# Mixture-of-experts step: gate and up weights with eight neighbouring rows per partition

## The diff under test

Row 8p+k of gate and up (and of the router's weights) goes to partition p as its k-th row, where it was row 128k+p. A partition so receives 8 KB of one matrix from one stretch of DRAM, and the set holds all of gate ahead of all of up, where they were side by side in each unit. The matmul's moving operand takes 256 columns of gate and 256 of up, 2048 columns apart (`gate_up_of`). Units are rounded in the order 0, 4, 1, 5, ... (`GATE_UP`), which has row k of both matrices ready in turn. The token rows are stored with their columns in the matching order: `mixer_in` reads the residual row with a step of eight elements and writes in order, and scale and shift are put in that order once for the prompt and once for the samples, with two copies each (`bcast`). The down weights are loaded as before.

```diff
--- before.py
+++ after.py
@@ -45,6 +45,8 @@
 NORD = NE + 1
 UG, UD = KD, KE * D // 512
 UW = UG + UD
+GATE_UP = [g * (UG // 2) + u for u in range(UG // 2) for g in range(2)]
+DOWN = list(range(UG, UW))
 FB = 4
 SBLK = 16
 CREP = NE * EB // 16
@@ -261,7 +263,7 @@
         sp.dma_start(vecs[16:24, :], a["g_mix"].rearrange("o (r p) -> (o r) p", p=P)).then_inc(S["small_in"], 16)
         sp.dma_start(dwr[0:TAPS, :], a["w_dw"][0]).then_inc(S["small_in"], 16)
         sp.dma_start(router_b[:], a["b_router"].to_broadcast([P, NE])).then_inc(S["small_in"], 16)
-        sp.dma_start(w_router[:], a["w_router"][0].rearrange("(k p) n -> p k n", p=P)).then_inc(S["small_in"], 16)
+        sp.dma_start(w_router[:], a["w_router"][0].rearrange("(p k) n -> p k n", k=KD)).then_inc(S["small_in"], 16)
         sp.dma_start(w_pool[:], a["w_pool"][0].rearrange("g c d -> c g d")).then_inc(S["small_in"], 16)
 
         def load_x(s, j):
@@ -274,12 +276,12 @@
                 load_x(s, j)
 
         shared = [a["ws_gate"][0], a["ws_up"][0], a["ws_down"][0]]
-        stage_gu = stage.rearrange("p (s u) (g n) -> p s u g n", s=2, g=2)
+        stage_gu = stage.rearrange("p (s u) n -> p s (u n)", s=2)[:, :, 0:UG * 512].rearrange("p s (g k n) -> p s g k n", g=2, k=KD)
         stage_d = stage.rearrange("p (s u) n -> p s (u n)", s=2)[:, :, UG * 512:]
 
         def load_w(set_, gate, up, down):
-            sp.dma_start(stage_gu[:, set_, 0:UG, 0, :], gate.rearrange("(k p) n -> p k n", p=P)).then_inc(S["w_landed"], 16)
-            sp.dma_start(stage_gu[:, set_, 0:UG, 1, :], up.rearrange("(k p) n -> p k n", p=P)).then_inc(S["w_landed"], 16)
+            sp.dma_start(stage_gu[:, set_, 0], gate.rearrange("(p k) n -> p k n", k=KD)).then_inc(S["w_landed"], 16)
+            sp.dma_start(stage_gu[:, set_, 1], up.rearrange("(p k) n -> p k n", k=KD)).then_inc(S["w_landed"], 16)
             sp.dma_start(stage_d[:, set_].rearrange("p (k n) -> p k n", k=KE), down.rearrange("(k p) n -> p k n", p=P)).then_inc(S["w_landed"], 16)
 
         def expert(e):
@@ -796,13 +798,13 @@
         landed = Goal(act, "act_landed", 3 * 48, 48)
         front_stored(act)
         act.wait_ge(S["w_landed"], 48)
-        round_w(0, range(UG))
+        round_w(0, GATE_UP)
         gx(0)
-        round_w(0, range(UG, UW))
+        round_w(0, DOWN)
         silu(0, 0)
         gx(1)
         act.wait_ge(S["w_landed"], 96)
-        round_w(1, range(UG))
+        round_w(1, GATE_UP)
         ht(0)
 
         def turn(q):
@@ -815,13 +817,13 @@
                 goes_on = act.value_load(btab[0:1, 4, ds(b, 1)], min_val=0, max_val=1)
                 with act.If(begins > 0):
                     landed.wait(S["w_landed"])
-                    round_w(sn, range(UG))
+                    round_w(sn, GATE_UP)
                 act.wait_ge(S["o_filled"], b)
                 wait(act, S["scatb"], 16 * (b - 2))
                 A.copy(ob[1 - j][:, 0:512], mx[0][:]).then_inc(S["o_act"], 1)
                 ht(b)
                 with act.If(goes_on > 0):
-                    round_w(sn, range(UG, UW))
+                    round_w(sn, DOWN)
 
         turn(0)
         with act.Fori(0, (MAXB - 1) // 2) as q:
@@ -932,7 +934,7 @@
             if not first:
                 dve.wait_ge(S["h2_st"], 16 * i)
                 dve.wait_ge(S["h_filled"], 2 * i)
-            chain(V.scalar_tensor_tensor(h2[0:nt, :], x1b[0:nt, :], st[0:nt, 10:11], A2b[0:nt, :], ALU.mult, ALU.mult))
+            chain(V.scalar_tensor_tensor(by_chunk(h2, nt, True), by_chunk(x1b, nt, False), st[0:nt, 10:11], by_chunk(A2b, nt, True), ALU.mult, ALU.mult))
             V.tensor_tensor(h2[0:nt, :], h2[0:nt, :], B2b[0:nt, :], ALU.add).then_inc(S["h2_ready"], 1)
 
         def route(lg, tiles=TPS, nt=P):
@@ -1022,6 +1024,7 @@
                 conv(s - 1, kind == "second")
             if has_post:
                 if kind == "second":
+                    dve.wait_ge(S["bc_in"], 64)
                     bcast(h2)
                     dve.wait_ge(S["zero_st"], 32)
                 for j in range(TPS):
@@ -1035,10 +1038,16 @@
                         slots(s - 2)
                 ti.step(TPS)
 
-        def bcast(gain, nt=P, sem_=None):
-
-            dve.wait_ge(S["bc_in"], 64)
+        def by_chunk(t, nt, is_by_chunk):
+
+            return t[0:nt, :].rearrange("t (k p) -> t k p" if is_by_chunk else "t (p k) -> t k p", k=KD)
+
+        def bcast(gain, nt=P):
+
             chain(V.scalar_tensor_tensor(A2b[0:nt, :], A2b[0:nt, :], 1.0, gain[0:nt, :], ALU.add, ALU.mult))
+            for t in (A2b, B2b):
+                chain(V.tensor_copy(by_chunk(gain, nt, True), by_chunk(t, nt, False)))
+                chain(V.tensor_copy(t[0:nt, :], gain[0:nt, :]))
 
         for j in range(TPS):
             xn_ms(j)
@@ -1083,7 +1092,7 @@
         last.then_inc(S["sm_y"], 1)
         dve.wait_ge(S["smod_in"], 48)
         dve.wait_ge(S["xin_in"][1], 16 * (NSUP + 1))
-        chain(V.scalar_tensor_tensor(A2b[0:NS, :], A2b[0:NS, :], 1.0, xin[1][0:NS, :], ALU.add, ALU.mult))
+        bcast(xin[1], NS)
         norm(NTILE, NS)
         route(NTILE)
         residual(NTILE, False, NS)
@@ -1159,22 +1168,22 @@
 
         def rest_w(sn, units):
 
-            for u in units:
+            for i, u in enumerate(units):
                 if isinstance(sn, int):
-                    dve.wait_ge(S["w_hi"], UW * sn + u + 1)
+                    dve.wait_ge(S["w_hi"], UW * sn + (u if u >= UG else i) + 1)
                 else:
                     rounded.wait(S["w_hi"])
                 at = ds(sn * UW + u, 1)
                 V.tensor_tensor(wl[:, at, :], stage[:, at, :], wh[:, at, :].bitcast(F32), ALU.subtract).then_inc(S["w_lo"], 1)
 
         front_stored(dve)
-        rest_w(0, range(UG))
+        rest_w(0, GATE_UP)
         gx(0)
-        rest_w(0, range(UG, UW))
+        rest_w(0, DOWN)
         dve.wait_ge(S["table_in"], 16)
         hidden(0, 0)
         gx(1)
-        rest_w(1, range(UG))
+        rest_w(1, GATE_UP)
         ht(0)
 
         def turn(q):
@@ -1187,13 +1196,13 @@
                 begins = dve.value_load(btab[0:1, 3, ds(b, 1)], min_val=0, max_val=1)
                 goes_on = dve.value_load(btab[0:1, 4, ds(b, 1)], min_val=0, max_val=1)
                 with dve.If(begins > 0):
-                    rest_w(sn, range(UG))
+                    rest_w(sn, GATE_UP)
                 dve.wait_ge(S["o_filled"], b)
                 wait(dve, S["scatb"], 16 * (b - 2))
                 V.tensor_copy(ob[1 - j][:, 512:1024], mx[1][:]).then_inc(S["o_dve"], 1)
                 ht(b)
                 with dve.If(goes_on > 0):
-                    rest_w(sn, range(UG, UW))
+                    rest_w(sn, DOWN)
 
         turn(0)
         with dve.Fori(0, (MAXB - 1) // 2) as q:
@@ -1468,6 +1477,10 @@
         def unit(sl, u):
             return [t[:, ds(sl * UW + u, 1), :].rearrange("p s n -> p (s n)") for t in (wh, wl)]
 
+        def gate_up_of(sl, k):
+
+            return [t[:, ds(sl * UW, UG), :].rearrange("p (g u) (h n) -> p g (u h) n", g=2, h=2)[:, :, k, :] for t in (wh, wl)]
+
         def gx(b, j, n):
 
             pe.wait_ge(S["gath"][j], n)
@@ -1490,7 +1503,7 @@
             wait(pe, S["hh_ready"], b - 1)
             for k in range(0, KD, 2):
                 pe.wait_ge(S["w_lo"], o * UW + k + 2)
-                last = split_mm(zb[j][:], [((xh[:, i, :], xl[:, i, :]), unit(sl, i)) for i in (k, k + 1)], k == 0, k == KD - 2)
+                last = split_mm(zb[j][:].rearrange("p (g n) -> p g n", g=2), [((xh[:, i, :], xl[:, i, :]), gate_up_of(sl, i)) for i in (k, k + 1)], k == 0, k == KD - 2)
             last.then_inc(S["gu_filled"], 1)
 
         def down(b):
```

## The computation

```python
h2 = modulate(rms_norm(x, g_ffn), sh2, sc2)     # h * (1 + scale) + shift
hf = h2.reshape(B * L, D)                       # D = 1024
idx, wts = route(hf, w_router, b_router)        # sigmoid(hf @ w_router), 8 of 64
...
def one_block(args):                            # 128 tokens of one expert
    tok_b, gate_b, e = args
    xb = xpad[tok_b]
    hb = jax.nn.silu(xb @ w_gate[e]) * (xb @ w_up[e])   # (1024, 256) each
    return (hb @ w_down[e]) * gate_b[:, None]           # (256, 1024)
...
shared = (jax.nn.silu(hf @ ws_gate) * (hf @ ws_up)) @ ws_down
x = x + g2[:, None, :] * (routed + shared).reshape(B, L, D)
```

## Where the time went without the edit

| what | us |
|---|---|
| median of 3 runs | 3222.57 (3219.03 to 3225.24) |
| span of the profiled execution | 3224.1 |
| TensorE matmul busy | 2685.4 (83%) |
| VectorE busy | 1778.0 (55%) |
| GpSimd busy | 1147.3 (36%) |
| ScalarE busy | 1058.2 (33%) |
| TensorE busy from 1900 to 2500 us | 552.55 of 600 |

### Profiler output for the unedited kernel

The page is one execution under the profiler, slowest core; times in us unless marked ns, Lnnn a source line. Parts: engine busy times, 40 slices in busy tenths (PEclk is TensorE's granted clock), DMA queues, the critical chain, the costliest instruction groups (busy, mean ns, idle before and its releaser), DMA issues.

```text
span 3224.1 us, 56738 instructions
## 1 busy us (share of the span) xinstructions
PE 2685.4 (83%) x11753; PEld 2015.7 (63%) x11754; DVE 1778.0 (55%) x3601; ACT 1058.2 (33%) x2213; POOL 1147.3 (36%) x1173
## 2 busy tenths in 40 slices
PE   6897787778777839999999998989999999999940
PEld 1174564555565517877777777777777777777730
DVE  1034785785677754355554466565645544445558
ACT  1022212112111213244443355454534443344411
POOL 0025525644753342323233322223332232232337
PEclk9998898898887769999999999999999999999975
DMA  7751001001000306567776688888887677667665
GB/s 267 294 228 43 30 33 53 20 33 59 7 33 33 121 16 191 116 193 226 220 214 181 187 253 245 230 254 241 252 225 217 194 211 207 182 177 195 174 177 203
DMA packets 255795, 518.50 MB, mean 161 GB/s; under 512 B 18222, under 2 KB 154375, under 8 KB 255588
## 3 DMA queue, kind: packets, MB, share of 16 engines
q1 hardware_dynamic: 199108, 327.34, 29.4%
q0 software_dynamic: 56624, 190.48, 24.7%
HBM read 386.48 MB, written 131.99 MB: 161 GB/s over the span
## 4 chain that ended last, share of the span: by engine, by line
PE 53%; POOL 15%; DMA 12%; issue 10%; DVE 5%; ACT 3%; ACTq 1%; DVEq 1%; POOLq 1%; SPq 0%
PE zb L1465 22%; PE mx L1465 11%; PE zb L1299 7%; POOL b_av L501 7%; DMA b_xg<-hf_d,b_gidx 5%; PE tp L1478 4%; POOL list_d L511 4%; DMA acc_d<-b_ob,b_sidx 3%; PE mx L1321 3%; PE zb L1263 2%; DMA b_big<-in_w_ada 2%; PE zb L1414 1%; ACT b_wh L794 1%; DVE b_wl L1168 1%; POOL b_pa L484 1%
## 5 line engine op out<-in xcount | busy, mean ns | idle before, releaser
L595 POOL DMA_INDIRECT acc_d<-b_ob,b_sidx x180 | 310.8, 1727 | 1067.2 <-DVE b_ob L1193 556.4
L1465 PE MATMUL zb<-b_wh,b_xh 128*128 x1448 | 589.7, 407 | 53.3 <-issue 33.8
L1465 PE MATMUL zb<-b_wh,b_xl 128*128 x1448 | 572.8, 396 | 0.0
L1465 PE MATMUL zb<-b_wl,b_xh 128*128 x1448 | 572.2, 395 | 0.0
L1168 DVE TENSOR_TENSOR b_wl<-b_win,b_wh (+1 forms) x780 | 481.3, 687 | 132.1 <-ACT b_wh L794 131.8
L794 ACT CAST b_wh<-b_win (+1 forms) x780 | 419.8, 621 | 147.0 <-issue 113.3
L1299 PE MATMUL zb<-b_hT,b_win 128*128 128x256 f32 x1536 | 364.9, 402 | 95.6 <-ACT b_sgt L671 94.6
L1299 PEld LDWEIGHTS zb<-b_hT,b_win 128*128 128x128 f32 x1536 | 310.7, 204 | 149.0 <-ACT b_sgt L671 97.4
L903 DVE SCALAR_TENSOR_TENSOR b_y<-b_a_buf,b_wdw,b_y 128x256 f32<-128x256 f32 x960 | 380.7, 481 | 0.0
L1465 PEld LDWEIGHTS zb<-b_wh,b_xh 128*128 128x128 f32 x1448 | 273.5, 189 | 131.3 <-issue 72.6
L1145 DVE SCALAR_TENSOR_TENSOR b_hh<-b_sgx,b_lt,zb 128x256 f32<-128x256 f32 x181 | 86.9, 480 | 477.7 <-ACT b_sgx L779 476.5
(11 more groups left out here) (242 smaller groups left out, 3211.8 us busy)
## 6 DMA issues: line engine op xcount, KB each, us to landing
b_win<-in_w_gate SPq DMA_DIRECT2D x64, 1024.0 KB, 6.3
b_win<-in_w_up SPq DMA_DIRECT2D x64, 1024.0 KB, 12.4
b_win<-in_w_down SPq DMA_DIRECT2D x64, 1024.0 KB, 14.5
b_big<-in_w_ada SPq DMA_DIRECT2D x12, 2048.0 KB, 9.0
acc_d<-b_x1b SPq DMA_DIRECT2D x1, 9216.0 KB, 35.0
b_xin<-in_x_prompt SPq DMA_DIRECT2D x16, 512.0 KB, 3.2
b_big<-in_w_ada_final SPq DMA_DIRECT2D x4, 2048.0 KB, 8.1
b_xres<-in_x_prompt SPq DMA_DIRECT2D x16, 512.0 KB
```

The source lines that it names most:

```text
L595: G.indirect_dma_start(acc_d, bass.IndirectOffsetOnAxis(ap=sidx[1 - j][:, 0:1], axis=0), ob[1 - j][:], None, compute_op=ALU.add).then_inc( ...
L1465: last = M.matmul(o, lhs, rhs, start=(first and n == 0), stop=(final and n == len(terms) - 1))
```

## On the chip

New time over old: 1.0333, so slower.

With gate and up in pieces of 8 KB the kernel takes 3329.87 us (median of 4 runs, 3327.77 to 3337.2) against 3222.7 us for the kernel before: ratio 1.0333, 95% interval 1.032 to 1.0347. It became 107 us slower.

A forecast was written before the change was run, and what follows sets the result against it. The prediction took TensorE as nearly always at work in the expert stage, so only transfer-bound waits and some issue gaps could be won. Sum: 3222.6 - 25 + 10 (copies in the front) = 3208 us, between 3165 and 3245.

The forecast's parts named there:

- get free engines earlier: Expert stage: gathers of token rows beside a gate and up load (median 5.7 us) would find DMA engines free sooner.
- half of the 40.8 us of transfer-bound waits: TensorE's expert-stage waits, 25.7 us for gathered rows and 15.1 us for the rest of the weights; half would go.
- 5 us of gaps: Small "issue" gaps of TensorE behind the transfer-bound waits in the expert stage; 5 us would go, part of -25 us.
- The 15.1 us that the sum also called transfer-bound: TensorE's expert-stage waits for the rounded-off rest of the weights, counted within the 40.8 us of which half would go.
- larger pieces save a sixth of the gate and up time: Weight transfers in the expert stage: 8 KB instead of 1 KB pieces would save an estimated sixth of that time.
- a load lands some 2 us sooner: Expert stage: a 3 MB weight load that lands in 14.5 us would come some 2 us sooner.
- the bytes and the matmuls stay the same: Matmuls, roundings and bytes moved were claimed to stay as they are.
- the eight added copies of 1024 columns: Front, on VectorE: four chained copies, twice, at about 1.28 us each, adding 10 us.
- the affine operation with a strided operand, taken as unchanged: Front, on VectorE: the strided read of the residual row would cost little if run at about 1.28 us.
- 0.27 to slower by over 0.2%: Whole kernel: chance 0.27 for slower by over 0.2%, beside 0.53 for faster by over 0.2% and 0.2 for within.

## Looking back

### Why the prediction was wrong

The prediction was 3208 us, with 3165 to 3245 as its range; the kernel took 3329.87 us, against 3222.7 before.

**Main cause.** Gate and up in 8 KB pieces delay the gathers of token rows that fly beside them, and TensorE waits for those gathers. A gather issued within 4 us behind the gate load of an expert took 9.3 us before and 10.9 us after (medians), every other one 5.2 us in both. That this is the cause is shown twice. With everything else of the change kept and only the pieces cut to 1 KB, the kernel took 3207.5 us, with 2 KB 3230.5, with 4 KB 3287.4, with 8 KB 3329.9. And with each gather issued one block earlier, so that TensorE waits for none, the changed kernel took 3147.1 us and the old one 3147.5 us: a difference of 107 us became 0.4 us, within the scatter of the runs.

**The step that failed** is the one that said that gathers beside the load "get free engines earlier", so that half of the 40.8 us of transfer-bound waits and 5 us of gaps would go: -25 us. The waits for gathered rows instead rose from 25.7 to 64.6 us, and the gaps ahead of the down product from 34.8 to 64.8 us. The cheaper weight transfers did not leave the engines free for the gather. In the pair of flights looked at, the weight queue moved more bytes while the gather flew, 2.79 MB instead of 1.88 MB beside the same 1.05 MB, in 65.6% of the engines' time instead of 61.1%, and the gather took 10.8 us instead of 9.6. The 15.1 us that the sum also called transfer-bound are a wait for VectorE's rest of the weights; they became 12.0 us. The flight of the gathers beside a load grows at each step of the piece size, from 8.5 us with 1 KB to 9.0, 10.1 and 10.9 us with 8 KB. How an engine divides its time between the two queues is not shown.

**What held.** That larger pieces save a sixth of the gate and up time, an estimate for which no row of before gives a source: the weight queue took 41.6% of the engines' time for 83.56 MB before and 34.5% for 79.41 MB after, 13% less for a megabyte. With the piece size alone changed (40.5% for 83.74 MB with 1 KB) it is 10% less; if all of that is laid to the two thirds of the bytes that are gate and up, it is 15% of their time, near the sixth. That saving was real and worth next to nothing: TensorE's wait for the rest of the weights fell by 3 us. That a load lands some 2 us sooner is not shown for 8 KB, where the view of the trace gives no landing; with 4 KB pieces its last third landed 13.3 us after its issue instead of 14.5. That the bytes and the matmuls stay the same held too: the median matmul is 395 ns in both. And the front costs some 7 us (the expert stage starts at 1223.6 instead of 1216.6 us) where 10 were forecast, though not by the terms forecast: the eight added copies of 1024 columns take 0.7 to 1.4 us, 7.6 us in all instead of 10, while the affine operation with a strided operand, taken as unchanged, went from 1.28 to 2.07 us, seventeen times. That is some 21 us more of VectorE's work for 7 us of time, so the front did not hang on VectorE throughout.

**What made it 107 us.** The prediction gave 0.27 to slower by over 0.2%, and its range ended at 3245 us. The gathers beside a load took 1.6 us longer in the median, and on the 22 that TensorE waited for before that would be 35 us, a third of the loss. The rest is gathers that had not been waited for, and what follows a late gather. TensorE's wait is the tail of the gather, so 1.6 us more on a flight is a large part of a wait of up to 5 us, and waits that were nothing become something (22 before, 31 after). Behind a late gather come up to 2.4 us of a second gap, and then the lower clock: the granted clock from 1900 to 2500 us fell from 0.99 to 0.95, and a matmul of the down product at a granted clock of 0.50 starts 0.43 us after the last instead of 0.23. Of the 94.9 us that the expert stage grew, the waits in TensorE's list make 53 (110 to 163 us in all); the down product's matmuls are busy 44.7 us longer in sum (920.7 against 876.0), which by the distances of their starts is some 37 us. Together that is 90 of the 94.9 us.

**A clue that stood in the profile of before.** The chain of waits ran 5% of its length through the gather, and three of its gathers between 1949 and 2137 us took 9.0 to 9.6 us against a median of 5.7. The last of them had been issued about 2 us after the gate load of the next expert (2126.70 and 2124.61 us). The gathers that matter are just those that fly beside a load: all 22 that TensorE waited for had been issued 1.1 to 2.4 us behind one. The median gather says nothing of them.

That gather and load meet is no accident, in the stretch looked at. The buffer of the gather was free at 2112.8 us, but GpSimd had the gather in line behind a scatter that waited 10.02 us for VectorE, busy with the new expert's weights until 2120.8 us. And the load of the next expert starts when VectorE has split the last unit of the set that it goes into, at 2124.2 us; SyncE waited for VectorE before each of the 61 loads. The same run of VectorE's work so sets off both (SyncE's waits from 1400 to 3050 us, then GpSimd's timeline, in the kernel before):

```profile
SPq L398 <- DVE b_wl L1168: 1470.4, 61, 157.2
2122.36 3.31 POOL L595 DMA_INDIRECT acc_d<-b_ob,b_sidx  x1 [10.02 <-DVE b_ob L1193]
2126.70 0.99 POOL L556 DMA_INDIRECT b_xg<-hf_d,b_gidx  x1 [0.82 <-POOL b_gidx L574]
```

**Open.** With 1 KB pieces the new order of rows made the expert stage 25 us shorter than before (1852.6 against 1877.9 us), with about as many packets; the gathers beside a load took 8.5 against 9.3 us, and the wait for gathered rows is 14.0 against 25.7 us. Why they are faster there was not tried. Nor does the profile say what the second gap behind a late gather waits for; it is only shown that it goes when the gathers are early. In the kernel's code two reads of a table into registers (`value_load`) stand between the wait for the gather and the down product; whether they make the gap was not tried.

### What to carry to other kernels

Before making a bulk transfer's pieces larger, look at what else flies at the same moment: if something short is waited for (a gather, a row of indices), larger pieces can delay it, as here (9.3 to 10.9 us beside a load), and the better bandwidth is paid by the one transfer that is on the path. Ask of each wait for a transfer first why it was issued so late; here an earlier place for the gather in GpSimd's order was worth 77 us in the old layout and 183 us in the new one, and made the two layouts equal. Look at the transfers that are waited for, not at the median one. Price a stall of TensorE by what it sets off as well, the slower clock behind it (here 0.50 for twelve matmuls behind gaps of 1.56 and 2.04 us), not by its length alone.

### What the runs showed of the hardware that was not expected

VectorE's operation on 128x1024 float32 elements with one operand read at a step of eight elements (32 bytes) took 2.07 us where the contiguous one took 1.28. No run here has another step. The added copies show it too: those that read at that step took 1.07 to 1.39 us, those in order 0.68 to 0.94.

The total rate of the DMA engines said little here of the one transfer that is waited for: during the two late gathers compared it was 355 GB/s in the slower kernel, where the gather took 10.8 us, and 304 GB/s in the faster one, where it took 9.6. Over the whole stretch from 1900 to 2500 us it was the other way round, 225 against 237 GB/s.
